# Bias rows written once and mirrored on TensorE; modulation as one contraction row of 1024-column units per step

**Profiler page.** How to read it: one execution, slowest core, us unless ns; L and a number is a source line. 1 busy time by engine, 2 the same in 40 slices (tenths; PEclk the granted TensorE clock), 3 DMA queues, 4 the chain that set the end, 5 groups by cost and what they waited for, 6 DMA issues and landing times.

```text
span 1961.9 us, 23289 instructions
## 1 busy us (share of the span) xinstructions
PE 1764.8 (90%) x8273; PEld 1026.6 (52%) x8273; DVE 914.2 (47%) x1636; ACT 530.1 (27%) x730; POOL 22.1 (1%) x66
## 2 busy tenths in 40 slices
PE   4888699999999999999999996998799969879997
PEld 3674533333333333333333335773688848738886
DVE  0776313322321331331331324775788856537886
ACT  1120012221221222222122122552333344424332
POOL 0000000000000000000000000000000000000000
PEclk8999599999999999999999997999899979989999
DMA  7998579999999999999999993996466444506662
GB/s 168 275 324 319 204 327 428 428 428 428 428 428 428 428 428 428 428 428 428 428 428 428 429 404 113 285 336 204 129 184 183 124 140 128 183 22 193 186 183 80
DMA packets 244361, 586.80 MB, mean 299 GB/s; under 512 B 9828, under 2 KB 208812, under 8 KB 219596
## 3 DMA queue, kind: packets, MB, share of 16 engines
q1 hardware_dynamic: 239888, 580.42, 78.0%
q10 hardware_dynamic: 4444, 6.03, 1.4%
HBM read 583.78 MB, written 2.64 MB: 299 GB/s over the span
## 4 chain that ended last, share of the span: by engine, by line
issue 90%; DVE 4%; DMA 3%; PE 1%; POOL 1%; DVEq 1%; ACT 0%; POOLq 0%; ACTq 0%; SPq 0%
DVE ps L1255 2%; DMA bias_scratch<-att_cols 2%; PE ps L713 1%; DMA scratch<-bias_scratch 1%; POOL stats L484 1%; DMA big<-in_w_mod 0%; DVE ps L1252 0%; DMA x_cols<-in_rel_bias 0%; DVE big L1257 0%; POOLq L483 0%; ACT scratch L999 0%; DVEq L1216 0%; DVE stats L1217 0%; DVE scratch L1240 0%; DVE x_rows L1352 0%
## 5 line engine op out<-in xcount | busy, mean ns | idle before, releaser
L844 PE MATMUL ps<-big,scratch 128*64 128x512 f32 x2048 | 450.8, 596 | 7.9 <-DMA big<-in_moe_w_gate_up 6.9
L1510 DVE TENSOR_TENSOR scratch<-ps,scratch 128x512 f32<-128x512 f32 x32 | 22.2, 693 | 674.6 <-PE ps L851 674.6
L844 PEld LDWEIGHTS ps<-big,scratch 128*64 128x64 f32 x2048 | 146.3, 138 | 306.7 <-issue 286.2
L735 PE MATMUL ps<-x_split,w_split 128*128 128x512 f32 x704 | 254.3, 403 | 11.2 <-DVE x_split L1176 5.6
L866 PE MATMUL ps<-big,scratch 128*64 128x512 f32 x1024 | 226.8, 595 | 30.9 <-DVE y_rows L1487 30.9
L738 PE MATMUL ps<-x_split,w_split 128*128 128x256 f32 x704 | 199.4, 283 | 0.0
L533 PE MATMUL ps<-x_cols,group_weights 128*128 128x256 f32 x768 | 183.3, 398 | 15.8 <-DMA group_weights<-in_a_w_in 13.4
L533 PEld LDWEIGHTS ps<-x_cols,group_weights 128*128 128x128 f32 x768 | 152.2, 201 | 40.6 <-DMA group_weights<-in_a_w_in 10.9
L735 PEld LDWEIGHTS ps<-x_split,w_split 128*128 128x128 f32 x704 | 134.4, 191 | 44.8 <-issue 11.9
L866 PEld LDWEIGHTS ps<-big,scratch 128*64 128x64 f32 x1024 | 70.7, 137 | 166.5 <-issue 127.9
L738 PEld LDWEIGHTS ps<-x_split,w_split 128*128 128x128 f32 x704 | 135.1, 192 | 1.6
(11 more groups left out here) (292 smaller groups left out, 1889.0 us busy)
## 6 DMA issues: line engine op xcount, KB each, us to landing
big<-in_moe_w_gate_up SPq DMA_DIRECT2D x128, 2048.0 KB, 21.8
big<-in_moe_w_down SPq DMA_DIRECT2D x64, 2048.0 KB, 18.3
big<-in_w_mod SPq DMA_DIRECT2D x32, 1536.0 KB, 7.5
group_weights<-in_w_qkv SPq DMA_DIRECT2D x48, 512.0 KB, 7.2
group_weights<-in_w_ffn_gate SPq DMA_DIRECT2D x44, 512.0 KB, 4.0
group_weights<-in_w_ffn_up SPq DMA_DIRECT2D x44, 512.0 KB, 5.3
group_weights<-in_w_ffn_down SPq DMA_DIRECT2D x44, 512.0 KB, 4.7
group_weights<-in_a_w_in SPq DMA_DIRECT2D x24, 512.0 KB, 9.2
```

Source lines behind the costliest of these rows:

```text
L735: mm(bank(4 + 2 * s + c), hi[:, c, k, :].bitcast(F32R), xs[:, k, :, :].bitcast(F32R), start=(k == 0), stop=False, skip_group_check=True)
L844: last = mm(bank(n, HALF, slice(CAP * c, CAP * (c + 1))), xeT[:, k, :], slot[k][:, c * D + n * HALF:c * D + (n + 1) * HALF], start=(k == 0 ...
```

**Starting point.**

| what | value |
|---|---|
| median of 3 runs | 1963.75 us |
| profiled execution: its time; its span | 1963.68 us; 1961.9 us |
| TensorE busy | 1764.8 us (90%) |
| VectorE busy | 914.2 us (47%) |
| DMA moved | 586.80 MB, mean 299 GB/s |
| modulation multiply-adds (L1255), 128x384 | x192, 119.4 us, 622 ns each |
| VectorE operation on 128x1024 (x_rows, L1352) | 1.22 us |
| w_mod loads | x32, 1536.0 KB each |
| w_qkv and a_w_in loads | x72, 512.0 KB each |

**Computes.**

```python
c_act = jax.nn.silu(c)
for i in range(DEPTH_2):
    mod = jnp.einsum('bd,dm->bm', c_act, w_mod[i]) + b_mod[i]        # 1024 -> 6 * 1024
    sh_a, sc_a, gt_a, sh_f, sc_f, gt_f = jnp.split(mod, N_MOD, axis=-1)
    h = modulate(rmsnorm(x, g_mix_pre[i]), sh_a, sc_a)
    ...
    x = x + gt_a[:, None, :] * rmsnorm(o, g_mix_post[i])
    h = modulate(rmsnorm(x, g_ffn_pre[i]), sh_f, sc_f)
    ...
    x = x + gt_f[:, None, :] * rmsnorm(y, g_ffn_post[i])
```

**Patch.**

- The bias rows go to DRAM once (8 x 384). The read gives partition p the rows shifted by +p; a matmul with an anti-diagonal matrix mirrors the partitions, and ScalarE copies the result back from PSUM. The flip stands before the first scores.
- The twelve modulation vectors (two layers of six) are split over the three attentions as 4, 5 and 3. A step handles one contraction row of each: 512 KB loaded, one VectorE operation on 128x1024, accumulated in SBUF over the eight steps.
- Shifts and scales are closed by one-column matmuls with ones, eight for each vector.
- x is loaded in two parts, the first q, k and v weights have a semaphore each, `c` is loaded in columns, and expert pairs and the output weight are issued earlier, between the steps. The decay rows' round trip through DRAM is issued by SyncE.

```diff
-        bias_d = nc.dram_tensor("bias_scratch", [8, P, 384], F32).ap()
+        bias_d = nc.dram_tensor("bias_scratch", [8, 384], F32).ap()
...
-            act.dma_start(bias_d, bias_row.unsqueeze(1).to_broadcast([8, P, 384])).then_inc(bias_written, 16)
+            act.dma_start(bias_d, bias_row).then_inc(bias_written, 16)
...
-            act.dma_start(bias_tiles, bass.AP(tensor=bias_d.tensor, offset=P - 1, ap=[[383, P], [P * 384, 8], [1, T]]))\
+            act.dma_start(bias_tiles, bass.AP(tensor=bias_d.tensor, offset=0, ap=[[1, P], [384, 8], [1, T]]))\
                .then_inc(bias_loaded, 16)
...
+            def flip_bias():
+
+                pe.wait_ge(bias_loaded, 16)
+                for n in range(4):
+                    last = mm(bank(4 + n), flip[:, :], bias_tiles[:, 2 * n:2 * n + 2, :], start=True, stop=True)
+                last.then_inc(bias_flipped, 1)
...
+                    if p == 0 and first:
+                        act.wait_ge(bias_flipped, 1)
+                        fn(bias_tiles.rearrange("p h c -> p (h c)"), banks(4, 2048), ACT.Copy).then_inc(bias_ready, 1)
...
-            def modulation(p, g, r):
+            def modulation(p, g):
 
                 dve.drain()
-                dve.wait_ge(mod_w[r], g * 16 + (16 * (NMB // 2) * p + 16))
-                w, acc = mstream[r], bank(5 + 2 * r, MB)
-                ts(acc, w[:, 0, :], cc[:, 0:1], None, ALU.mult)
-                dve.drain()
-                for k in range(1, KD - 1):
-                    stt(acc, w[:, k, :], cc[:, k:k + 1], acc, ALU.mult, ALU.add)
-                    dve.drain()
-                stt(macc[:, ds(g * (2 * MB) + r * MB, MB)], w[:, KD - 1, :], cc[:, KD - 1:KD], acc,
-                    ALU.mult, ALU.add).then_inc(mod_summed, 1)
+                for r in range(MOD_N[p]):
+                    dve.wait_ge(mod_w[r], g * 16 + 16 * (KD * (p if r < 3 else (p if r == 3 else 0)) + 1))
+                    acc, w, c = macc[p][r], mstream[p][r], cc[:, ds(g, 1)]
+                    if isinstance(g, int) and g == 0:
+                        last = ts(acc, w, c, None, ALU.mult)
+                    else:
+                        last = stt(acc, w, c, acc, ALU.mult, ALU.add)
+                    last.then_inc(mod_summed, 1)
...
-            def modulation_columns(p, r):
-
-                if r == 0:
-                    pe.wait_ge(modfin_gates, p + 1)
-                else:
-                    pe.wait_ge(modfin_read, TT * p + 1)
-                for n in range(16):
-                    last = pe.transpose(bank(4 + n // 4, P, at=(n % 4) * P),
-                                        macc[:, (24 * r + n) * P:(24 * r + n + 1) * P], ident[:, :])
-                last.then_inc(modfin_turned, 1)
+            def modulation_columns(p):
+
+                pe.wait_ge(mod_summed, MOD_SUMS[p + 1])
+                for n, r in enumerate(((0, 1, 3), (0, 2, 3), (0, 1))[p]):
+                    for k in range(KD):
+                        last = mm(bank(4, 1, at=KD * n + k), macc[p][r][:, k * P:(k + 1) * P], ones[:, 0:1], start=True,
+                                  stop=True)
+                last.then_inc(modfin_cols, 1)
...
+                for g in range(2, NG):
+                    if p == 2:
+                        sp.wait_ge(part_low, 3 * (g - 1))
+                    else:
+                        sp.wait_ge(qkv_done, NG * p + g - 1)
+                    att_weights(p, g, g // 2, g % 2)
+                    mod_rows(p, g - 1)
+                    if p == 0 and g in (2, 4):
+                        expert_pair(0, 3 + g // 2)
+                    if p < 2 and g == 5:
+                        sp.dma_start(wo_r, rows_of(w_out[p])).then_inc(wo_loaded, 16)
+                    if g == 6:
+                        gate_rows(p)
+                mod_rows(p, NG - 1)
```

More of the change, by code:

```diff
@@ L38 @@
 NEG = -1e30
[L39 to L44, removed]
+MOD_N = (4, 5, 3)
+MOD_FIRST = (0, 4, 9)
+MOD_SUMS = (0, 32, 72, 96)
+R_WO, R_ACC, R_STREAM, R_GTG1, R_BMOD = 0, 8192, (12288, 13312), 20480, 22528
 SLOT = 2048
@@ L84, in block_kernel @@
         ident = sb("ident", [P, P])
+        flip = sb("flip", [P, P])
         ones = sb("ones", [P, P])
@@ L117, in block_kernel, with chunk @@
         wo_r = R[:, R_WO:R_WO + 8 * D].rearrange("p (k n) -> p k n", k=KD)
-        macc = R[:, R_ACC:R_ACC + MODW]
-        mstream = [R[:, R_STREAM + s * KD * MB:R_STREAM + (s + 1) * KD * MB].rearrange("p (k n) -> p k n", k=KD)
-                   for s in range(2)]
+        def chunk(at):
+            return R[:, at:at + D]
+        macc = [[chunk(R_ACC + r * D) for r in range(4)], [chunk(R_ACC + r * D) for r in range(5)],
+                [YB[:, 0, :], YB[:, 1, :], chunk(13312)]]
+        mstream = [[chunk(R_STREAM[0] + r * D) for r in range(4)], [chunk(R_STREAM[1] + r * D) for r in range(5)],
+                   [XT[:, 0:4, :].rearrange("p k t -> p (k t)"), XT[:, 4:8, :].rearrange("p k t -> p (k t)"),
+                    chunk(19456)]]
         gtg = [GTG0[:, :, :], R[:, R_GTG1:R_GTG1 + 2 * D].rearrange("p (a n) -> p a n", a=2)]
-        bmod_rows = R[:, R_BMOD:R_BMOD + 2 * D].rearrange("p (a n) -> p a n", a=2)
+        bmod_rows = [SC[:, 6528:6528 + D].unsqueeze(1),
+                     R[:, R_BMOD:R_BMOD + 2 * D].rearrange("p (a n) -> p a n", a=2),
+                     R[:, R_BMOD:R_BMOD + D].unsqueeze(1)]
         slot = [R[:, s * SLOT:(s + 1) * SLOT] for s in range(SLOTS)]
@@ L196, in block_kernel @@
         ncumR = LNC[0:16, 1, 0:256]
-        bias_d = nc.dram_tensor("bias_scratch", [8, P, 384], F32).ap()
+        bias_d = nc.dram_tensor("bias_scratch", [8, 384], F32).ap()
         cum_d = nc.dram_tensor("cum_scratch", [16, T], F32).ap()
         consts_ready = sem("consts_ready")
-        x_loaded = sem("x_loaded")
+        x_loaded = [sem(f"x_loaded{t}") for t in range(TT)]
+        first_w = [sem(f"first_w{c}") for c in range(3)]
         small_loaded = sem("small_loaded")
@@ L210, in block_kernel @@
         bias_loaded = sem("bias_loaded")
+        bias_flipped = sem("bias_flipped")
+        bias_ready = sem("bias_ready")
         vec_turned = sem("vec_turned")
         vec_ready = sem("vec_ready")
-        cond_ready = sem("cond_ready")
+        cond_loaded = sem("cond_loaded")
+        br_loaded = sem("br_loaded")
         silu_ready = sem("silu_ready")
@@ L244, in block_kernel @@
         at_ready = sem("at_ready")
-        mod_w = [sem(f"mod_w{s}") for s in range(2)]
+        mod_w = [sem(f"mod_w{r}") for r in range(5)]
         mod_summed = sem("mod_summed")
@@ L248, in block_kernel @@
         modfin_gates = sem("modfin_gates")
-        modfin_turned = sem("modfin_turned")
+        modfin_cols = sem("modfin_cols")
         modfin_read = sem("modfin_read")
@@ L328, in att_weights @@
             def att_weights(p, g, half, s):
+                first = p == 0 and isinstance(g, int) and g == 0
                 src = rows_of(w_qkv[p]).rearrange("p k (c n) -> p k c n", c=3)
@@ L332, in att_weights, with mod_rows, gate_rows @@
                     sp.dma_start(G[:, s, c * D:(c + 1) * D].rearrange("p (k n) -> p k n", k=KD),
-                                 src[:, :, c, ds(g * P, P)]).then_inc(att_w[s], 16)
-            def mod_block(p, m, s):
-                sp.dma_start(mstream[s], rows_of(a["w_mod_2"][p])[:, :, ds(m * MB, MB)]).then_inc(mod_w[s], 16)
+                                 src[:, :, c, ds(g * P, P)]).then_inc(first_w[c] if first else att_w[s], 16)
+            def mod_rows(p, g):
+                for r in range(MOD_N[p]):
+                    if g > 0:
+                        sp.wait_ge(mod_summed, MOD_SUMS[p] + MOD_N[p] * (g - 1) + r + 1)
+                    L, m = divmod(MOD_FIRST[p] + r, 6)
+                    sp.dma_start(mstream[p][r],
+                                 a["w_mod_2"][L].rearrange("(p k) n -> p k n", k=KD)[:, g, m * D:(m + 1) * D])\
+                      .then_inc(mod_w[r], 16)
+            def gate_rows(p):
+                gates = ((2,), (5, 8), (11,))[p]
+                for n, m in enumerate(gates):
+                    L, m = divmod(m, 6)
+                    sp.dma_start(bmod_rows[p][:, n, :], bcast(a["b_mod_2"][L][m * D:(m + 1) * D]))\
+                      .then_inc(modvec_loaded, 16)
+                    name = "g_mix_post_2" if m == 2 else "g_ffn_post_2"
+                    sp.dma_start(gtg[L][:, m // 3, :], bcast(a[name][L])).then_inc(modvec_loaded, 16)
             def attention_loads(p):
@@ L346, in attention_loads @@
                     sp.wait_ge(ew_used, n_items * SLOTS)
[L347 to L353, removed]
-                        else:
[L355 to L361, removed]
+                if p == 2:
+                    sp.wait_ge(ncum_ready, 1)
+                    sp.dma_start(cum_d, ncumR).then_inc(ncum_written, 16)
+                    sp.wait_ge(flog_done, 1)
+                    sp.wait_ge(xlo_ready, 2)
+                    mod_rows(p, 0)
+                    sp.wait_ge(ncum_written, 16)
```

(125 more changed lines are left out.)

23 lines of the change are left out of this document (6 added, 17 removed).

**Predicted.** TensorE's own work, about 12.5 us a step, was to become the first attention's limit, nearly met by the transfers. The terms summed as 29 + 2 - 11 = 20 us won, giving 1943 us, range 1927 to 1957.

**After the run.** The edit hardly moved the run time (-0.22%).

The changed kernel takes 1959.99 us (median of 10 runs, 1956.67 to 1961.23) against 1963.66 us (10 runs of the kernel before, 1960.85 to 1966.11). The ratio is 0.9978, 95% interval [0.9968, 0.9987]: 4 us faster where 20 were forecast, and outside the range given (1927 to 1957 us).

What follows compares the result with a forecast made beforehand.

Steps and rivals of the forecast that it cites:

- Earlier start by writing the bias rows once: First attention: the bias write shrinks 128 times, so first probabilities are turned at 44 instead of 59 us; 15 us won.
- Lighter steps: First attention: fewer VectorE operations and loads per step; seven steps win 15 us less some 5 of stalls.
- The two together: First attention: the earlier start and the lighter steps less stalls, forecast at 25 us in sum.
- The lead passes the experts unchanged: Experts: all 29 us carry through, as they run at 422 GB/s with the engines full and only shift.
- The first projection wins 4 us: First projection: the 3.57 us wait and the transposes go, 24 column sums come; 4 us won.
- The second attention wins 2 us: Second attention: set by TensorE; 2 us won.
- The third attention loses 11 us: Third attention: 24 new VectorE operations, 28 us, cost 6 us on the path, sums on TensorE 5 us; 11 us lost.

**Why the prediction was wrong.**

The forecast was 20 us, 4 were measured. The main cause of the small gain is that the change is two things of opposite sign. Writing the bias rows once is worth 24 us by itself: alone in the kernel before it gave 1938.83 against 1962.61 us. All the rest takes 20 us back (ratio 0.9978 for the whole, 0.9876 for the bias part alone). Most of that is the closing of shifts and scales by one-column matmuls: with transposes in their place the changed kernel ran at 0.9900, 15 us better, and in its trace the three projections together were 14.3 us shorter. The step of the forecast that failed is this one: the first projection was to win 4 us and lost 2.5.

- Earlier start by writing the bias rows once, forecast at 15 us: right in kind, sized too small. The first probabilities were turned (transposed for the values) 18.4 us earlier (41.05 against 59.45 us), and 19.6 us earlier with the bias part alone (39.89 us).
- Lighter steps, forecast at 10 us, with stalls of 5 us taken off: from the first turned probabilities to the last values the first attention went from 103.0 to 96.4 us, 6.6 us. A step without a wait was as forecast (12.3 us, 41.05 to 53.31), but the stalls were 13 us: TensorE waited 9.1 us for step weights, and the q and k matmuls behind the two longer waits took 8.86 and 9.28 us instead of 7.07, 4 us more. Moving the expert and output loads behind the steps took these waits away and brought 6 us in all.
- The two together were forecast at 25 us, and the first attention won 25.7. That they came out so near is luck: one was too small by 3 to 5 us and the other too large by 3.
- The lead passes the experts unchanged: right. It was 25.0 us at the first expert and 23.7 us behind the last. They are still at 413 GB/s with the DMA share at 0.98.
- The first projection wins 4 us, as the transposes and a wait of 3.57 us for VectorE go and 24 column sums come: this step failed, and with the same sums in the second projection it is the one that turned the sum. What goes is 3.57 us of waiting and 3.88 us of transposes, so a gain of 4 us leaves some 3.5 us for the 24 sums. They took 5.80 us in the first projection, and the clock behind them was granted at 0.50, so that four gate records took 3.76 us instead of 1.88. The wait didn't go either: VectorE had the rows' normalization still to do, for which TensorE waited 4.86 us where it had waited 3.57 and 1.40 us, and it does so with the transposes too. The first two projections became 2.5 us longer each; with transposes they were 6.2 and 6.1 us shorter than that. With the same sums written 128 columns wide they stayed 5.5 us long and the clock stayed at 1.00, which gave 6 us in the total. So the lower clock is the one-column form's, and the rest is two records for each sum against one for each transpose, at 115 and 119 ns a record.
- The second attention wins 2 us: wrong. It and its projection lost 4.4 us, 2.5 in the projection. In the attention TensorE waited 3.9 us once for weights after the early load of the output weight; with that load behind the steps the attention took 136.1 us, against 138.8 in the changed kernel's trace and 136.9 before. The loss is rather understated: this trace began the stage at a higher clock, which saved it 3.0 us in the first matmuls, and two kernels with the same code there took 142.6 and 142.9 us.
- The third attention loses 11 us, 6 to VectorE in the steps and 5 to sums on TensorE: right. It lost 12.0 us, counted with the feed-forward before it: 5.2 in the steps, where the copy of k runs behind three multiply-adds of 1.28 us, and 6.8 in the projection, where sums (3.63 us) and gates (2.48 us) stand that were not there before. With these operations cut to one column the step went back from 13.4 to 12.4 us, though the total (ratio 0.9965 against 0.9978) moved only within the intervals.

On the clock, the Trainium skill says in "TensorE: Matmul & The Clock Gate", section "What's actually happening", that the gate between 1.2 and 2.4 GHz goes by how busy the array has been. The trace agrees on the two levels; but by its busy column the stretch of the sums, in which the clock fell, was full (5.70 of 5.70 us), as it was in the kernel that differed only in the width of these matmuls and kept 1.00 (5.70 of 5.70 us). The same page, section "LDWEIGHTS (loading the stationary operand)", says that the time of a weight load goes by the columns of the weights; for 128 of them its formula gives an estimate of 107 ns. The trace comes near it: 48 records, each with its load of 128 columns, took 5.80 us, 121 ns each, with one column moved, and 5.52 us, 115 ns each, with 128.

About 3 us stay open: the changed kernel's profiled run was that much below its median, and no trace shows a run at the median. The 3.0 us that the clock saved in the second attention of that run would be enough for it, but that is not shown.

**What to carry to other kernels.**

Price a reduction on TensorE by its weight loads and records, not by the columns it writes, and look at the clock granted behind it. Before a wait is counted as won, look at what the awaited engine still has to do for the next step: here 3.57 us of waiting went and 3.46 us came back at the next wait. Try each part of a mixed change alone: here the smallest part held more than the whole gain. Work moved from a stage that waits for VectorE to one that is nearly full of TensorE is free only if it doesn't stand ahead of what TensorE needs next.

**What was not expected of the hardware.**

- A float32 matmul with 128x128 weights of its own that moves one column takes about as long as one that moves 128 (5.80 and 5.52 us for 48 records in the first projection, 3.63 and 3.73 us for 32 in the third).
- Such one-column matmuls, issued without a gap for 5.7 us, were followed by 3.6 us at 0.50 of the clock; 128-column ones in the same place were followed by 1.00.
- Writing 8 rows of 1.5 KB to DRAM took 5.8 to 5.9 us against 34.88 us for 1024 of them, and reading them back as overlapping rows took 12.43 and 13.24 us against 11.70 us from separate copies.
